# Two-layer mixer and expert kernel: the last expert pass of a layer, the seam between the layers and the order of the routing are rearranged

## The diff under test

In the last pass of each layer the gate and up matrices are multiplied apart, into two banks, and the sync engine loads the last two gates ahead of the last two ups. The four tiles of g2 and the scatter of the pass before are put ahead of them. The last four down matrices are loaded by column halves, all first halves ahead of all second halves, and the final scatter of a half and its update of x no longer wait for the other half. At the seam, two modulation chunks of layer 2 are loaded first, into slots that the last gate and up products free, and multiplied ahead of the turning of x; the input chunks take other slots. In the routing, the shared expert's products of the second stream are spread between the gathers, VectorE makes the third bfloat16 part of h directly, and the load of the up matrix into slot 4 waits for fewer of those products. ScalarE makes the decays of both streams function by function. The core of the diff:

```diff
+ADA_SEAM = 2
+
+
+def chunk_list(layer):
+    if layer == 0:
+        chunks = [("in", I_CONV), ("in", I_NAX), ("ada", 0), ("in", I_QK), ("ada", 1), ("in", I_V), ("ada", 2), ("in", I_GG)]
+    else:
+        chunks = [("ada", m) for m in range(ADA_SEAM)] + [("in", c) for c in (I_CONV, I_NAX, I_QK, I_V)]
+        chunks += [("ada", 2), ("in", I_GG)]
+    return (chunks + [("ada", m) for m in range(3, ADA_MADE[layer])] + [("out", half) for half in range(OUT_CHUNKS)]
+            + [("shared", 0)])
...
+SEAM_SLOTS = (1, 3, 2, 0)
+CHUNK_SLOTS = [[n % PRE_SLOTS for n in range(PRE[0])]]
+CHUNK_SLOTS += [[SEAM_SLOTS[n] if n < len(SEAM_SLOTS) else (2, 0, 1)[(n - len(SEAM_SLOTS)) % PRE_SLOTS] for n in range(PRE[layer])]
+                for layer in range(1, DEPTH)]
...
+G2_BANKS = (6, 7, 5, 6)
+LAST_BANKS = (4, 7)
...
-                     "GGDDGGDDGGDDGGGGDDDDGGDDGGDDGGDDGGDDGGDDGGGGDDDDGGDDGGGGDDDD")
+                     "GGDDGGDDGGDDGGGGDDDDGGDDGGDDGGDDGGDDGGDDGGGGDDDDGGDD")
+LAST = 4
+LAST_GATE_UP = ((0, 0), (0, 1), (1, 0), (1, 1), (2, 0), (3, 0), (2, 1), (3, 1))
...
                 for n in range(PRE[layer]):
-                    if n < PRE_SLOTS and layer == 0:
+                    if n == (ADA_SEAM if layer else 0):
+                        if layer:
+                            experts_done(4)
+                        dma_in(sp, bias_rows, A["b_ada"][layer, 0:4 * P * ADA_FIRST].rearrange("(r n) -> r n", n=P), s["norm_in"])
+                        for i, name in enumerate(("norm_mix", "norm_ffn")):
+                            dma_in(sp, gains[KT * i:KT * (i + 1), :], A[name][layer].rearrange("(k n) -> k n", k=KT), s["norm_in"])
+                    earlier = [m for m in range(n) if pre_slot(m) == pre_slot(n)]
+                    if earlier:
+                        chunk_used(sp, earlier[-1])
+                    elif layer == 0:
                         sp.wait_ge(s["first_done"], pre_slot(n) + 1)
-                    elif n < PRE_SLOTS:
+                    elif CHUNKS[layer][n][0] == "ada":
+                        gate_up_done(sp, pre_slot(n))
+                    else:
                         experts_done(pre_slot(n))
                         if pre_slot(n) == 0:
                             sp.wait_ge(s["x_done"], len(QUARTERS) * layer)
...
                     else:
+                        sp.wait_ge(s["ada_kept"], past("ada_kept") + ADA_LATER)
+                        load_bias(sp, layer, ADA_FIRST, ADA_CHUNKS, s["bias_in"])
                         load_gate_up(sp, pre_slot(n), [A[w][layer] for w in ("sh_w_gate", "sh_w_up")], s["shared_in"],
                                      "(k p) n -> p k n")
                         load_down(sp, pre_slot(n), A["sh_w_down"][layer], s["shared_in"])
...
                     if not earlier_in_slot(k) and expert_slot(k) == 4:
-                        sp.wait_ge(s["sh_gu"], past("sh_gu") + STREAMS)
+                        sp.wait_ge(s["sh_low"], past("sh_low") + 1)
...
+                for c, j in LAST_GATE_UP:
+                    k = EXPERTS - LAST + c
+                    e = chosen_expert(k)
+                    if j == 0:
+                        gate_free(k)
+                    load_half(sp, expert_slot(k), j, A[("exp_w_gate", "exp_w_up")[j]][layer, bass.ds(e, 1)][0],
+                              (gate_in[expert_slot(k)], s["up_last"])[j])
+                for half in range(2):
+                    for k in range(EXPERTS - LAST, EXPERTS):
+                        e = chosen_expert(k)
+                        if half == 0:
+                            down_free(k)
+                        cols = slice(512 * half, 512 * (half + 1))
+                        dma_in(sp, slot_down(expert_slot(k)).rearrange("p (j n) -> p j n", j=2)[:, :, cols],
+                               A["exp_w_down"][layer, bass.ds(e, 1)][0].rearrange("(p j) n -> p j n", j=2)[:, :, cols],
+                               (down_in[expert_slot(k)], s["down_last"])[half])
...
         def ada_bank(m):
+            if current[0] and m < ADA_SEAM:
+                return bank(4 + m, 0, P)
...
                 else:
+                    for m in range(ADA_SEAM):
+                        ada_step(m)
                     modulation(0, 6)
-                    for st in range(STREAMS):
-                        turn_x(0, st)
+                    turn_x(0, 0)
+                    pe.wait_ge(s["ada_kept"], past("ada_kept") + ADA_SEAM)
+                    turn_x(0, 1)
...
                     mm(bank(st2), lrT[:, P * st2:P * (st2 + 1)], wg[:], start=True, stop=True).then_inc(s["z_shown"], 1)
                 project(I_NAX)
-                ada_step(0)
+                if layer == 0:
+                    ada_step(0)
                 project(I_QK)
-                ada_step(1)
+                if layer == 0:
+                    ada_step(1)
...
-                shared_gate_up(1, range(3, KT)).then_inc(s["sh_gu"], 1)
+                shared_gate_up(1, range(3, 4)).then_inc(s["sh_low"], 1)
+                shared_gate_up(1, range(4, 5))
...
+                def half_gate_up_pass(b, tiles, j):
+                    for kt in range(KT):
+                        for first, slot in tiles:
+                            last = mm(ps[first:first + TILE, LAST_BANKS[j], 0:FF], X_e[:, b, kt, first:first + TILE],
+                                      gate_up(slot, kt)[:, j, :], start=(kt == 0), stop=(kt == KT - 1))
+                    return last
...
-                for st in range(STREAMS):
-                    pe.wait_ge(s["sh_act"], past("sh_act") + st + 1)
-                    a_in = acts[:, st, :].rearrange("t (p j) -> t j p", j=2)
-                    for j in range(2):
-                        last = nc.tensor.transpose(bank(4 + st, P * j, P * (j + 1)), a_in[:, j, :], ident[:])
-                    last.then_inc(s["sh_turned"], 1)
+                shared_gate_up(1, range(5, 6))
                 pe.wait_ge(s["X_kept"], past("X_kept") + 1)
                 gather(6, G[0], 1).then_inc(s["X_shown"], 1)
+                shared_gate_up(1, range(6, KT)).then_inc(s["sh_gu"], 1)
...
+                def scatter_before(p):
+
+                    pe.wait_ge(s["hot_ready"], past("hot_ready") + p)
+                    for half in range(2):
+                        pe.wait_ge(s["Y_left"], past("Y_left") + 4 * (p - 1) + 2 * half + 2)
+                        last = scatter_parts(half)
+                    last.then_inc(s["scattered"], 1)
...
+                p = PASSES - 1
+                used = range(EXPERTS - LAST, EXPERTS)
+                pe.wait_ge(s["X_kept"], past("X_kept") + 2 * PASSES)
+                pe.wait_ge(s["Y_kept"], past("Y_kept") + 2 * p)
+                for u in range(3):
+                    show_g2(u)
+                scatter_before(p)
+                pe.wait_ge(s["g2_kept"], past("g2_kept") + 1)
+                show_g2(3)
+                for k in used:
+                    pe.wait_ge(gate_in[expert_slot(k)], past(f"gate_in{expert_slot(k)}") + 32 * len(earlier_in_slot(k)) + 16)
+                half_gate_up_pass(p % 2, tiles(p), 0).then_inc(s["gate_last"], 1)
+                pe.wait_ge(s["g2_kept"], past("g2_kept") + 3)
+                pe.wait_ge(s["up_last"], past("up_last") + 16 * LAST)
+                half_gate_up_pass(p % 2, tiles(p), 1).then_inc(s["gu_done"], 1)
+                pe.wait_ge(s["S_ready"], past("S_ready") + PASSES)
+                turn_weights()
+                pe.wait_ge(s["act_done"], past("act_done") + PASSES)
+                turn_acts().then_inc(s["turned"], 1)
+                for k in used:
+                    pe.wait_ge(down_in[expert_slot(k)], past(f"down_in{expert_slot(k)}") + 16 * (len(earlier_in_slot(k)) + 1))
+                pe.wait_ge(s["g2_kept"], past("g2_kept") + 4)
+                pe.wait_ge(s["turn_kept"], past("turn_kept") + PASSES)
+                down_pass(tiles(p), 0).then_inc(s["Y_shown"], 1)
+
+                def last_scatter(st, half):
+
+                    mm(bank(2 * st + half), turn[:, FF + P * st:FF + P * (st + 1)], Y[:, 512 * half:512 * (half + 1)],
+                       start=False, stop=False, skip_group_check=True).then_inc(s["summed"], 1)
+
+                pe.wait_ge(s["Y_kept"], past("Y_kept") + 2 * PASSES - 1)
+                last_scatter(0, 0)
+                pe.wait_ge(s["down_last"], past("down_last") + 16 * LAST)
+                down_pass(tiles(p), 1, Y_BANKS[1]).then_inc(s["Y_shown"], 1)
+                last_scatter(1, 0)
+                pe.wait_ge(s["Y_kept"], past("Y_kept") + 2 * PASSES)
+                last_scatter(0, 1)
+                last_scatter(1, 1)
...
+                    if layer and u % 2:
+                        keep_ada(u // 2)
...
                     if p == PASSES - 1:
-                        keep_g2(0)
-                        keep_g2(1)
-                    act.wait_ge(s["gu_done"], past("gu_done") + p + 1)
+                        for u in range(4):
+                            keep_g2(u)
```

(120 more changed lines are left out.)

99 lines of the change are left out of this document (34 added, 65 removed).

## The program it belongs to

```python
def trunk_layer(x, cvec, lw, gla_s0, k_ctx, v_ctx):
    sh1, sc1, g1, sh2, sc2, g2 = ada_mod(cvec, lw['w_ada'], lw['b_ada'])   # silu(c) @ w_ada + b_ada
    h = rms_norm(x, lw['norm_mix']) * (1 + sc1) + sh1
    ... = jnp.split(h @ lw['w_in'], split_points, axis=-1)
    ...                                  # gated linear attention, convolution, neighbourhood attention
    mix = jnp.concatenate([gla_o, conv_o, from_heads(na)], axis=-1) @ lw['w_out']
    x = x + g1 * mix
    h = rms_norm(x, lw['norm_ffn']) * (1 + sc2) + sh2
    x = x + g2 * moe(h, ...)

# moe: gate holds 8 chosen weights of 64 for each token
act = jax.nn.silu(jnp.einsum('td,edf->tef', t, w_gate)) * jnp.einsum('td,edf->tef', t, w_up)   # f = 256
routed = jnp.einsum('tef,efd->td', act * gate[:, :, None], w_down)
shared = (jax.nn.silu(t @ sh_gate) * (t @ sh_up)) @ sh_down
```

## Baseline

| what | value |
|---|---|
| time, median of 3 runs | 1424.39 us (1424.26 to 1427.96) |
| the profiled execution's own time | 1424.85 us |
| its span in the profile | 1423.0 us |
| TensorE (PE) busy | 1327.8 us, 93% |
| VectorE (DVE) busy | 555.9 us, 39% |
| ScalarE (ACT) busy | 381.5 us, 27% |
| moved by DMA | 501.48 MB, mean 352 GB/s |
| chain that ended last, by engine | PE 72%, DMA 16%, DMA issue of the sync engine 4%, DVE 3% |
| chain, by line | gate and up products (L1136) 22%, down products (L1155) 9%, waits for up matrices 15%, modulation products (L393) 3% |
| PE waits for up matrices of the experts (L1136) | 29.3 us in 8 waits |

### Its profile

The page is one execution under the profiler, slowest core; times in us unless marked ns, Lnnn a source line. Parts: engine busy times, 40 slices in busy tenths (PEclk is TensorE's granted clock), DMA queues, the critical chain, the costliest instruction groups (busy, mean ns, idle before and its releaser), DMA issues.

```text
span 1423.0 us, 28709 instructions
## 1 busy us (share of the span) xinstructions
PE 1327.8 (93%) x11906; PEld 697.4 (49%) x11957; DVE 555.9 (39%) x1387; ACT 381.5 (27%) x695; POOL 122.3 (9%) x323
## 2 busy tenths in 40 slices
PE   5999999999999998998889999999999989899996
PEld 4675866444444443443356666644444434344342
DVE  3291656233333232332235638343333333323322
ACT  1414214222222222222123231332222222222221
POOL 7370600000000000000000024000000000000000
PEclk8999999999999999999989999999999999999998
DMA  9765995899999999999955775859999999999994
GB/s 350 260 214 200 385 345 236 322 394 420 421 420 420 420 420 421 420 420 420 375 204 176 269 259 192 329 215 364 422 420 421 420 420 420 421 420 421 420 420 179
DMA packets 110755, 501.48 MB, mean 352 GB/s; under 512 B 14992, under 2 KB 21020, under 8 KB 60956
## 3 DMA queue, kind: packets, MB, share of 16 engines
q1 hardware_dynamic: 110108, 498.49, 87.7%
q0 software_dynamic: 384, 1.05, 0.2%
q10 hardware_dynamic: 128, 0.03, 0.0%
HBM read 496.29 MB, written 3.24 MB: 351 GB/s over the span
## 4 chain that ended last, share of the span: by engine, by line
PE 72%; DMA 16%; SPq 4%; DVE 3%; ACT 2%; issue 2%; POOL 0%; ACTq 0%; DVEq 0%
PE ps L1136 22%; PE ps L1155 9%; DMA ring<-in_exp_w_up 8%; DMA extra<-in_exp_w_up 7%; PE ps L1114 7%; PE ps L1162 6%; PE ps L823 5%; PE ps L1006 4%; SPq L419 3%; PE ps L820 3%; PE ps L393 3%; PE ps L937 1%; PE ps L1069 1%; PE ps L765 1%; DMA ring<-in_w_ada 1%
## 5 line engine op out<-in xcount | busy, mean ns | idle before, releaser
L1136 PE MATMUL ps<-ring,h 128*32 128x512 f32 x2112 | 366.2, 612 | 26.2 <-DMA ring<-in_exp_w_up 16.7
L1155 PE MATMUL ps<-ring,work 128*32 128x512 f32 x1056 | 191.2, 598 | 1.7 <-ACT work L1552 1.7
L1136 PEld LDWEIGHTS ps<-ring,h 128*32 128x32 f32 x2112 | 101.6, 113 | 184.2 <-issue 184.2
L1136 PE MATMUL ps<-store,h 128*32 128x512 f32 x512 | 154.6, 622 | 12.6 <-DMA extra<-in_exp_w_up 12.6
L1114 PEld LDWEIGHTS ps<-tm,work 128*128 128x128 bf16 x2496 | 144.4, 98 | 44.3 <-issue 43.1
L1136 PE MATMUL ps<-extra,h 128*32 128x512 f32 x704 | 159.1, 599 | 2.0 <-issue 2.0
L1114 PE MATMUL ps<-tm,work 128*128 128x128 bf16 x2496 | 156.9, 219 | 0.3 <-ACT h L1528 0.3
L1948 DVE TENSOR_TENSOR work<-work,ps 128x256 f32<-128x256 f32 x52 | 21.9, 421 | 263.8 <-ACT work L1545 263.8
L1162 PE MATMUL ps<-s,hot 128*128 128x512 bf16 x350 | 108.2, 379 | 7.8 <-issue 7.7
L1954 DVE TENSOR_SCALAR store<-ps,sm 128x512 f32<-128x512 f32 x100 | 74.8, 748 | 103.0 <-PE ps L1155 103.0
L1557 ACT CAST s<-store 128x512 bf16<-128x512 f32 x100 | 61.8, 618 | 178.9 <-DVE store L1954 178.9
(11 more groups left out here) (319 smaller groups left out, 1602.8 us busy)
## 6 DMA issues: line engine op xcount, KB each, us to landing
ring<-in_exp_w_gate SPq DMA_DIRECT2D x86, 1024.0 KB, 21.6
ring<-in_exp_w_up SPq DMA_DIRECT2D x86, 1024.0 KB, 24.9
ring<-in_exp_w_down SPq DMA_DIRECT2D x86, 1024.0 KB, 25.4
ring<-in_w_ada SPq DMA_DIRECT2D x24, 2048.0 KB, 11.5
extra<-in_exp_w_gate SPq DMA_DIRECT2D x22, 1024.0 KB, 22.3
extra<-in_exp_w_up SPq DMA_DIRECT2D x22, 1024.0 KB, 25.1
cat<-in_exp_w_down SPq DMA_DIRECT2D x22, 1024.0 KB, 25.2
store<-in_exp_w_gate SPq DMA_DIRECT2D x20, 1024.0 KB, 19.6
```

The lines of the kernel that those rows point to most:

```text
L1136: last = mm(ps[first:first + TILE, 4, :], X_e[:, b, kt, first:first + TILE], gate_up(slot, kt), start=(kt == 0), stop=(kt == KT - 1))
L1155: last = mm(ps[first:first + TILE, y_bank, :], turn[:, P * j + first:P * j + first + TILE], down(slot, j, half), start=(j == 0), stop=(j = ...
```

## Expected

The expert passes were taken as bound by their weight stream. Gains of 14 us in the last passes, about 4 and 1 to 2 at the seam and 1 to 2 per layer from routing gave about 21: 1403 us, between 1392 and 1413.

## Measured

Change in run time: -0.69%.

The changed kernel takes 1414.92 us (median of 7 runs, 1413.77 to 1420.28) against 1425.26 us for the kernel before on the same chip: a ratio of 0.9931, with a 95% interval of 0.9919 to 0.9943. It is faster by about 10 us; 21 us were forecast, and the time lies above the range. The profiled execution has a span of 1412.1 us against 1423.0.

A forecast was written before the change was run, and what follows sets the result against it.

The forecast's parts named there:

- its parts: Gains forecast: 7 us in each layer's last pass, about 4 and 1 to 2 at the seam, 1 to 2 per layer from routing.
- What bounds the kernel at the end of a layer: End of both layers: the landing of the last up matrix sets the clock, with 26.9 us in series behind it in layer 2.
- The gain of a last pass: Last pass of each layer: about 19.5 us instead of 26.9 behind the last up, taken as 7 us per layer.
- work that fits into the idle time: Last pass: some 9 us of gate tiles, scatter and gate products move ahead; only the idle 5 to 6 us can take them.
- half of the additions overlap: End of the last pass: half of the additions to x now overlap, within the about 19.5 us behind the last up.
- The terms that the forecast named for the time behind the last up: Up products about 5 us, turns 1.7, first down half 1.85, copy and scatter 1, second half 1.85, additions half overlapped: about 19.5.
- the overlap at the seam: Two modulation products move from a busy TensorE stretch into the wait for x, near 2 us each, so about 4 us gained.
- a faster turning of x: At the seam: the products fill idle time before the turning, whose 6.66 us for 32 products look slow; 1 to 2 us gained.
- The way to be slower: At the seam: input chunks queue behind 4 MB of modulation weights, TensorE waits some 15 to 20 us, 1430 us; slower 0.03.
- The routing: Routing of each layer: the second half of slot 4 is freed earlier, 1 to 2 us gained per layer.

## Review

### Why the prediction was wrong

- **The outcome and its main cause.** The change makes the kernel faster by 10.3 us (1425.26 to 1414.92). The gain comes from the last pass of each layer, 14.0 us in the traces. With the scatter and two tiles of the second gate put back behind the gate and up products, the gate products waiting for the last up matrix, and the seam left as changed, the kernel took 1426.1 us, as long as before. The forecast took 21 us, the lower end of its parts, which add up to 21 to 24. It missed because the seam, which was to add 5 to 6 us, cost some 2 to 4.5 (3.9 in the pair of traces that differ by it alone). Another 1.6 us go at the very end.
- **What bounds the kernel at the end of a layer** was forecast as the landing of the last up matrix, with all else in series behind it. For the kernel before the trace agrees: TensorE waits 5.1 us for that landing in both layers. In the changed kernel TensorE comes to the gate products at 1387.92 us without waiting, and with the gate products made to wait for the last up too the wait was only 0.6 us and the time 1415.1 us. From there TensorE's own order is the bound.
- **The gain of a last pass, 7 us in each layer,** came out as 6.8 (a lead of 1.25 us grows to 8.0) and 7.2 us (5.3 to 12.5). The size was right, but in part by luck, as one part was left out and another did not come. Up to the turning of the activations (their transposition) the gain is 7.3 and 7.6 us, where the forecast had 5 to 6 from work that fits into the idle time. What was left out is the clock: without the idle wait of 5 us the gate and up products run at a granted clock of 1.00 instead of 0.73 in layer 1, and take 7.09 us instead of 9.66 (9.93 in layer 2). Behind the turning the forecast let half of the additions overlap. One of the four does, so the additions at the end take 4.3 us instead of 5.8. But TensorE now waits 0.8 us for the copy of the first half and scatters it for 1.1 us before it begins the second down half, so that the tail is 12.5 us in both layers, where it was 11.9 and 12.1. The terms that the forecast named for the time behind the last up also come to 17 to 18 us, with half of the additions at 2.9, and not to the 19.5 that it took.
- **The column halves of the down matrices** were taken as part of that overlap. With whole matrices the first down products waited 4.1 and 3.1 us and the kernel took 1420.6 us, so without them 5.7 us of the gain would be lost: they became worth something because the rest got shorter.
- **The step that failed is the overlap at the seam.** The forecast put two modulation products into TensorE's wait for x as if the wait could take them, and counted about 4 us for their absence behind it and 1 to 2 us for a faster turning of x. These two gains came, the first in part: from the end of the turning to the first pass of layer 2 it takes 220.4 us, against 223.4 with the old order at the seam, and the turning takes 3.78 us instead of 6.66. But the products did not fit into the wait. From the last scatter product to the turning it was 7.2 us in the kernel before, of which 3.9 were a standstill that the profile does not explain, and 6.5 us in the changed kernel with the old order at the seam. In the changed kernel the standstill is still there: TensorE starts the products 4.82 us after the last scatter product, stops 2.48 us inside them, and runs them at a granted clock of 0.50, for 7.5 us. That is 14.8 us until they are done, and the turning stands behind them. It starts 13.3 us after x is complete, with the old order at the seam 3.8 us after. Of the 8 us lead 1.4 are left when the turning ends (738.25 to 736.82). With the seam alone put back the kernel took 1411.4 us, and the way from x to the first pass of layer 2 is 233.6 us; in four kernels with the changed seam it is 235.5 to 238.1.
- **Two other readings of the seam fell.** ScalarE keeps the first product between the squares of x, and those wait 10.8 us for it; with all squares first the norm of x (its scale for each token) is ready 8.8 us before the turning, which still starts behind the products, 15.4 us instead of 16.0 after the last scatter product (1412.4 us). And the gaps are not waits for the weights: products of the same shape from a constant had the same gaps, 4.90 and 2.33 us (one run). What causes the two gaps stays open.
- **The way to be slower** that was named, input chunks that come late behind 4 MB of modulation weights, did not happen: the first input product follows the turning at 736.82 us without a wait. The loss at the seam is of another kind and smaller.
- **The routing** was to give 1 to 2 us in each layer, and about the lower end of that came. In layer 1 the first pass comes to the turning of its activations 2.8 us earlier (270.06 to 267.27 us) and 1.25 us are left at the last-but-one pass; no run here shows where the rest goes. In layer 2 the seam, the mixing and the routing together lose 2.8 us with the seam as changed, and gain 1.1 with it put back (233.6 against 234.7 us before), which is no more than the traces differ among themselves.
- **At the very end** 1.6 us go: from the last update of x to the end of the span it is 4.1 us, before it was 2.5. The last two stores land in a median of 3.1 us there (2.2 before). No run here shows why.

### What to carry to other kernels

Before work is moved into a wait, split the idle time by what ends it: of the 7.2 us between the last scatter and the turning only 1.8 were a wait for the norm, and the 3.9 us that the profile does not explain came back ahead of the moved work as 4.8. Work for an engine that runs in order must not stand ahead of the critical work unless it surely ends first: take its price there from rows after an idle stretch (7.5 us and two gaps), not from rows in a busy one (3.9 us). A wait that is filled pays twice when the products behind it had run at the lower clock, and that gain shows in the duration of the rows, not in the waits.

### What the runs showed of the hardware

- TensorE's granted clock went with what it did before: at 1.00 (2.4 GHz) in the last pass without an idle wait, 0.73 on average right after an idle wait of 5.1 us, 0.50 (1.2 GHz) in the products behind 4.8 us of idle time at the seam. The level can rise on the way: with the scatter put back behind the gate and up products, the same two products ran at 0.55 up to the second gap and at 1.00 behind it. The 64 matmuls of a modulation product took 1.96 us at the higher level; the 128 of two took 7.5 us at the lower.
- After the last scatter of layer 1 TensorE stood still for 3.9 us (before), 4.8 us (changed) and 4.1 to 5.4 us (the experiments) without a cause in the profile, and in the kernels with two products ahead of the turning again for 2.3 to 2.7 us inside them, after the 54th or 55th. Behind the scatter stand the load of a count and the branch over the path for surplus tokens, and in the changed kernel's first gap an instruction queue moved one packet of 0.02 MB while weights were still moving. Such packets are no rarity (137 in the whole run), and none moved in the second gap. The Trainium skill, in "Runtime: NRT & Kernel Launch", section "Instruction fetch mechanics", says that instructions come in blocks of 16 KiB and that a taken branch outside the present window waits for the transfer of its target. The first gap, of 4.8 us behind that branch, agrees with that rule. No run took the branch away, so the cause is an inference, and the second gap, with no branch near it, stays open.
